# Causal mask of the prompt attention: added in PSUM by VectorE, or by a bf16 product with the identity

**Profiler page.** The page is one execution under the profiler, slowest core; times in us unless marked ns, Lnnn a source line. Parts: engine busy times, 40 slices in busy tenths (PEclk is TensorE's granted clock), DMA queues, the critical chain, the costliest instruction groups (busy, mean ns, idle before and its releaser), DMA issues. The chain is left out here.

```text
span 2604.0 us, 44694 instructions
## 1 busy us (share of the span) xinstructions
PE 2470.5 (95%) x19150; PEld 2320.4 (89%) x19150; DVE 1590.5 (61%) x2384; ACT 930.3 (36%) x1553; POOL 139.9 (5%) x214
## 2 busy tenths in 40 slices
PE   7999999899999989999999999689899999999997
PEld 5988999899999989998985777569899999989996
DVE  6422247887777764665355444976787777764553
ACT  4210124533333334543343554034533333344442
POOL 1000000000000000000002000210000000010000
PEclk8999999999999999999999999999999999999998
DMA  9677232222223265554210031882222222265563
GB/s 349 220 260 266 84 107 92 76 90 74 74 74 95 63 208 181 185 170 126 69 33 21 21 142 71 339 292 87 90 74 89 83 74 74 71 202 175 182 183 108
DMA packets 325190, 343.70 MB, mean 132 GB/s; under 512 B 14701, under 2 KB 297106, under 8 KB 312381
## 3 DMA queue, kind: packets, MB, share of 16 engines
q1 hardware_dynamic: 301393, 205.48, 25.6%
q0 software_dynamic: 23600, 135.35, 13.8%
HBM read 289.19 MB, written 51.82 MB: 131 GB/s over the span
## 5 line engine op out<-in xcount | busy, mean ns | idle before, releaser
L1530 DVE TENSOR_TENSOR w_lo<-w_raw,w_hi 128x1024 fp32r<-128x1024 f32 (+1 forms) x198 | 227.4, 1159 | 215.1 <-ACT w_hi L1026 214.4
L1026 ACT ACTIVATE w_hi<-w_raw 128x1024 fp32r<-128x1024 f32 (+1 forms) x198 | 197.4, 1006 | 314.1 <-DMA w_raw<-in_ffn_w_out 148.9
L2412 PE MATMUL ps<-h_hi,w_hi 128*128 128x344 f32 x816 | 266.6, 327 | 7.9 <-DVE h_lo L1649 3.4
L2413 PE MATMUL ps<-h_lo,w_hi 128*128 128x344 f32 x816 | 262.5, 322 | 0.0
L2414 PE MATMUL ps<-h_hi,w_lo 128*128 128x344 f32 x816 | 262.5, 322 | 0.0
L2471 PE MATMUL ps<-h_hi,w_hi 128*128 128x344 f32 x608 | 196.5, 323 | 3.8 <-DVE h_lo L1718 2.3
L2473 PE MATMUL ps<-h_hi,w_lo 128*128 128x344 f32 x608 | 194.1, 319 | 0.0
L2472 PE MATMUL ps<-h_lo,w_hi 128*128 128x344 f32 x608 | 193.9, 319 | 0.0
L1285 ACT ACTIVATE op_hi_Y<-op_raw_Y 128x512 fp32r<-128x512 f32 x80 | 50.6, 632 | 332.9 <-DVE op_raw_Y L1949 170.4
L2412 PEld LDWEIGHTS ps<-h_hi,w_hi 128*128 128x128 f32 x816 | 155.1, 190 | 14.5 <-issue 4.3
L2471 PE MATMUL ps<-kept_hi,w_hi 128*128 128x344 f32 x448 | 146.0, 326 | 10.5 <-DVE w_lo L1530 6.7
(11 more groups left out here) (402 smaller groups left out, 6278.4 us busy)
## 6 DMA issues: line engine op xcount, KB each, us to landing
w_raw<-in_ffn_w_out SPq DMA_DIRECT2D x96, 512.0 KB, 4.1
mod_late<-in_mod_w SPq DMA_DIRECT2D x40, 1024.0 KB, 9.8
fr<-in_ffn_w_in SPq DMA_DIRECT2D x80, 512.0 KB, 4.8
act_d<-g_sb POOLq DMA_DIRECT2D x36, 516.0 KB, 5.7
w_raw<-in_ffn_w_out SPq DMA_DIRECT2D x48, 384.0 KB, 3.4
xc<-x_d POOLq DMA_DIRECT2D x12, 1376.0 KB, 6.9
x_d<-xc POOLq DMA_DIRECT2D x9, 1376.0 KB, 5.4
w_raw<-in_sc_w_in SPq DMA_DIRECT2D x24, 512.0 KB, 3.9
```

The source lines that it names most:

```text
L1026: act.activation(w_hi[k.slot][:, 0:k.kt, :], w_raw[k.slot][:, 0:k.kt, :], ACT.Copy).then_inc(hi_ready, 1)
L1530: dve.tensor_tensor(w_lo[k.slot][:, 0:k.kt, :], w_raw[k.slot][:, 0:k.kt, :], w_hi[k.slot][:, 0:k.kt, :].bitcast(F32), ALU.subtract).then_i ...
L2412: pe.matmul(o, w_hi[k.slot][:, t, :], h_hi[:, t, up_cols(c)], start=t == 0, stop=False)
L2413: pe.matmul(o, w_hi[k.slot][:, t, :], h_lo[:, t, up_cols(c)], start=False, stop=False)
```

**Starting point.**

| | us |
|---|---|
| median of 3 runs | 2606.57 (2599.49 to 2617.97) |
| profiled execution | 2605.84 (span 2604.0) |
| TensorE matmul busy in the span | 2470.5 (95%) |
| VectorE busy | 1590.5 (61%) |
| ScalarE busy | 930.3 (36%) |
| stretch of the prompt attention | about 1423 to 1617 of the span |

**Reference program.**

```python
SEQ, N_HEADS, QK_NOPE_DIM, QK_ROPE_DIM, V_HEAD_DIM = 1024, 8, 128, 64, 128

def mla_attend_block(q_lat, q_pe, kv_lat, k_pe, q_pos, k_pos):
    s = (jnp.einsum('bthc,bsc->bhts', q_lat, kv_lat, preferred_element_type=jnp.float32)
         + jnp.einsum('bthr,bsr->bhts', q_pe, k_pe, preferred_element_type=jnp.float32)) * ATTN_SCALE
    mask = k_pos[None, :] <= q_pos[:, None]
    s = jnp.where(mask[None, None], s, jnp.finfo(jnp.float32).min)
    p = jax.nn.softmax(s, axis=-1).astype(kv_lat.dtype)
    return jnp.einsum('bhts,bsc->bthc', p, kv_lat)
```

**Modification.** The product of the identity with the mask tile is taken out of every unit, and with it the bf16 identity and its copy at the start. VectorE instead adds the same bf16 mask tile to the unit's last 128 score columns, in place in PSUM, and waits for that to finish before its row maximum.

```diff
             pool.wait_ge(const_ready, 4)
-            pool.tensor_copy(ident_b[:], ident[:]).then_inc(const_ready, 1)
...
             def top(n):
                 dve.wait_ge(s_mm, n + 1)
+                k0 = q_tile(n) * P
+                step(dve.tensor_tensor(score_ps(n)[:, k0:k0 + P], score_ps(n)[:, k0:k0 + P], mask_b[:], ALU.add))
+                settle()
                 dve.tensor_reduce(st[:, 0, n % 4:n % 4 + 1], score_ps(n), AX.X, ALU.max, negate=True
                                   ).then_inc(nm_ready, 1)
...
-            pe.wait_ge(const_ready, 5)
+            pe.wait_ge(const_ready, 4)
...
                     pe.matmul(o, qno[:, h, rows], kno[:, h, k0:k1], start=True, stop=False)
-                    if b == i // 4:
-                        pe.matmul(out[:, k1 - P:k1], ident_b[:], mask_b[:], start=False, stop=False,
-                                  skip_group_check=True)
                     pe.matmul(o, qr[h][:, rows], khi[:, k0:k1], start=False, stop=False)
                     ins = pe.matmul(o, qr[h][:, rows], klo[:, k0:k1], start=False, stop=True)
```

More of the change, by code:

```diff
@@ L251, in build @@
     ones = small("ones", [P, P])
-    ident_b = small("ident_b", [P, P], BF16)
     mask_b = small("mask_b", [P, P], BF16)
```

**Outcome.** About level: a run takes 0.23% less time than it did.

| | before | with the change |
|---|---|---|
| median, us (20 runs each) | 2605.86 | 2601.11 |
| ratio to before, 95% interval | | 0.9977 (0.9967 to 0.9987) |
| profiled span, us | 2604.0 | 2598.4 |
| start of the first unit's first score product, us | 1423.62 | 1418.59 |
| start of the last unit's first score product, us | 1615.38 | 1605.13 |

A forecast was written before the change was run, and what follows sets the result against it. The prediction took TensorE to bound the prompt attention, the only part changed. From 2606.6 us it took 7.5 us for the removed products and added 1 us for waits, giving about 2600 us, range 2591 to 2610 us.

The forecast's parts named there:

- TensorE is the limit, and its stream is priced by the distance between starts: Prompt attention: TensorE, busy 193.27 of 194.00 us, bounds it; products cost the distance between starts, not their 14.0 us duration.
- 0.12 us for each product, 7 to 8 us in all: TensorE's stream in prompt attention: block with mask product 1.44 us, without 1.32; removing 64 products saves 7 to 8 us.
- VectorE has room, and the three-unit lag hides the addition: Prompt attention: VectorE gains 21 to 26 us, about 110 of 187; TensorE takes probabilities three units later, hiding most.
- 1 us for waits where a score bank comes free later: Prompt attention: allowance of 1 us for waits because the longer chain from scores to probabilities frees score banks later.
- The way to a slower kernel, TensorE waiting in every unit by the full addition: Prompt attention: waits of 0.4 us per unit for banks, 26 us more against 7.5 less, about 2625 us; no separate chance.
- The savings reach the end: After prompt attention: decode page loads use tiles it frees, so its earlier end moves all that follows; no separate size.

**Why the prediction was right, and where a term was off.**

**The main cause.** The kernel became 0.23% faster (0.9977, 0.9967 to 0.9987; about 6 us) because 64 small products left TensorE's stream in a stage, the prompt attention, where TensorE is busy almost without a break (193.27 of 194.00 us). The stage runs in 64 units, one for each head and tile of 128 queries. With neither product nor addition (the mask left out) the distance from the first unit's start to the last unit's fell from 191.76 to 185.28 us, 6.48 us; with product and addition together it was 192.76 us; with the change, 186.54 us. Removal gives 6.5 us and the addition takes 1.0 to 1.3 back. The bf16 identity and its copy went with the product, but the price is not theirs: the kernel before shows it within one unit, between a block with the product and one without.

**What the number alone shows.** The forecast was 2600 us, 6.5 us under the time before; the runs give 6.0 us (3.4 to 8.6), with a median of 2601.11 us. The range of 2591 to 2610 us held the time before as well, so that the time fell into it says nothing of the mechanism; that rests on the distances inside the stage. The forecast also started from the median of three runs, 2606.57 us, where 20 runs give 2605.86.

**TensorE is the limit, and its stream is priced by the distance between starts: right.** The block without a product took 1.32 us, with one 1.44, with three 1.55, and the block of the changed kernel 1.32. The product's row shows 14.0 us of duration for 64 of them, and removing them gave less than half. The Trainium skill, page "Perfetto Trace Analysis", section "Identifying the Most-Contended Engine", says that TensorE's busy time does not tell how close a kernel is to the engine's limit, because its instructions are pipelined. The rows here bear out that durations misprice such work: 14.0 us shown, 6.5 paid.

**0.12 us for each product, 7 to 8 us in all: mis-sized.** The price was read from one block and multiplied by 64. Over a whole head of the steady state a product costs 0.111 us (24.76 against 23.87 us for eight), 7.1 us for 64. In the first head only half is gained: it took 21.27 us before and 20.85 with neither product nor addition, 0.42 instead of 0.89 us, mainly since there TensorE's waits for the first probabilities and for a score bank grew from 0.73 to 1.07 us when its products were fewer. The term was 6.5 us, not 7.5.

**VectorE has room, and the three-unit lag hides the addition: right.** The estimate was 0.33 to 0.40 us with its wait, from the 0.284 us of a 128-column maximum; the addition takes 0.296 us, and the maximum starts 0.33 to 0.34 us behind its start. The Trainium skill, page "VectorE: DVE Perf Modes", section "The TRN2 errata — SBUF-src ops pay a fixed extra latency per instruction", has (N + 151) / 0.96 ns for an fp32 `tensor_tensor` of 512 and 2048 columns; for 128 columns that is an estimate of 291 ns. The trace, with one operand and the result in PSUM, agrees within 2%. VectorE's busy time in the stage rose from 86 to 105 us and its idle time for scores fell by about as much. ScalarE's waits for the maximum doubled to 27.8 us without a price: a steady head (eight units) takes 23.92 us with the addition and 23.87 without.

**1 us for waits where a score bank comes free later: right in size, half right in kind.** The addition costs 1.0 to 1.3 us, and 0.98 us of it is in the first head (21.83 us with it, 20.85 with neither), where the pipeline fills. TensorE's waits there are 1.07 us without the addition and 1.79 with it; against the kernel before (0.73 us), those for a score bank went from 0.24 to 0.76 us and the one for probabilities, at which the term put nothing, from 0.49 to 1.03. That the size came out so near is in part luck, as the wait for probabilities went by way of a memset on GpSimd that the forecast did not have. The memset follows a copy that stands behind the first two units' additions, so it ended 0.67 us later with the addition than without (7.65 and 6.98 us behind the stage's start), and the first normalisation of probabilities, 0.54 to 0.55 us behind the memset's end in both, 0.66 us later. Each addition alone puts off its own unit by 0.34 us.

**The way to a slower kernel, TensorE waiting in every unit by the full addition: did not occur.** It would have cost 26 us. How far off it was is shown by the addition done three times in a row, 0.66 us more in each unit: the stage grew by 9.3 us of the 42 us added. 2.0 us of that are in the first head; each later one is 1.04 us longer, mostly as TensorE waited 0.51 us for ScalarE's copies of the transposed probabilities, held up behind a late exponential.

**The savings reach the end: right within the scatter.** The profiled stage is 5.2 us shorter and the ratio says 3.4 to 8.6 us. That nothing of it is lost behind the stage is not shown more closely than that, because the rest of the span differs by as much between single executions: the stage began 5.0 us earlier in the changed kernel, and what follows it took 4.9 us more.

**What to carry to other kernels.**

Where TensorE is busy without a break, price a product by the distance between starts over a whole period of the steady state, with and without it, and not by its duration or by one instance; then leave out the periods in which the pipeline fills. An operation moved to an engine with idle time was nearly free here because its consumers run three units later, but follow the in-order queues behind it as well: the slack that ends first may be that of a third engine's unrelated copies. A change of a quarter of a per cent can be believed when the stage's own distances repeat (the steady heads of the kernel before take 24.71 to 24.78 us), even if single executions of the whole spread over 18 us.

**What the runs showed of the hardware that was not expected.**

**A second product with the same operands costs half of the first.** At a granted clock of 1.00 (2.4 GHz), between fp32 and fp32r products the first bf16 product of 128 columns cost 0.111 us in the stream and each further one right behind it 0.055 us (three in a block of 1.55 us, one in 1.44, none in 1.32), although the profile shows a weight load for every one of them. The Trainium skill, page "TensorE: Matmul & The Clock Gate", section "Back-to-back issue gap", gives 134 cycles for an isolated product of 128 columns at 2.4 GHz, an estimate of 56 ns, and about 81 ns for each in a stream with a weight load before every product. The further products agree with the 56 ns although each has its weight load; the first agrees with neither. What the other half of the first is was not isolated.

**VectorE was held up while GpSimd cleared a tile.** Timelines of GpSimd and VectorE in the first head of the kernel before, then of the changed kernel, and there the same normalisation two heads later:

```profile
1428.47 2.23 POOL L954 MEMSET q_bd<- 128x2560 f32 x1 [4.56 <-DVE qlat L2174]
...
1429.45 1.80 DVE L2168 TENSOR_SCALAR p_big<-p_big,st 128x1024 f32<-128x1024 f32 x1
```

```profile
1424.01 2.23 POOL L952 MEMSET q_bd<- 128x2560 f32 x1 [5.13 <-DVE qlat L2175]
...
1424.65 2.13 DVE L2169 TENSOR_SCALAR p_big<-p_big,st 128x1024 f32<-128x1024 f32 x1
...
1470.18 0.76 DVE L2169 TENSOR_SCALAR p_big<-p_big,st 128x1024 f32<-128x1024 f32 x1
```

The normalisation took 2.13 us instead of 0.76 and ended 0.54 us after the memset did (1426.78 and 1426.24); the kernel before shows 1.80 us, 0.55 us after its memset's end. In all six kernels measured, whose memsets end between 6.98 and 8.96 us behind the stage's start, this operation ends 0.54 to 0.55 us after the memset, and in the seven later heads it takes 0.75 to 0.76 us. TensorE's wait of 1.03 us for probabilities in the first head ends with this very operation, so there the memset is a likelier target than the mask: with 0.76 us the normalisation would end at 1425.41, an estimate, and TensorE begins to wait only at 1425.81. The Trainium skill, page "SBUF — State Buffer", section "SBUF: two separate sides", describes a port pair that VectorE and GpSimd hold exclusively for a whole instruction; the rows fit that. No run here moved the memset, so this is read, not shown by trial.
